# Reordering the stretch between the attention output and the first expert pair of a two-layer decoder

### Which function is being tuned?

```python
for l in range(2):                                  # DEPTH 2, D 1024, 256 tokens
    sh1, sc1, g1, sh2, sc2, g2 = split(silu(c) @ w_ada[l] + b_ada[l], 6)
    u = x * (1 + sc1) + sh1
    y = token_mixer(u, ...)                         # attention branches, ends in "merged @ w_o"
    x = layer_norm(ALPHA * x + (1 + g1) * y)
    u = x * (1 + sc2) + sh2
    scores = sigmoid(u @ w_router)                  # 64 experts, group-limited top 8
    y = sum over the chosen experts of w_e * (silu(u @ w_gate[e]) * (u @ w_up[e])) @ w_down[e]
    y += (silu(u @ w_sg) * (u @ w_su)) @ w_sd       # the shared expert
    x = layer_norm(ALPHA * x + (1 + g2) * y)
```

### Which lines change?

The transposes of tile 0 move into the middle of the last quarter of the output projection. The order on TensorE after it becomes: router and shared expert of tile 0, transposes of tile 1, two of the four column sums, router of tile 1, the other two sums, shared expert of tile 1. `next_reduced` moves to the very end of the layer, and VectorE uses its result between the two tiles of the second norm. Each norm takes up its sums half by half. The splits of x go by tile, the copies on ScalarE and the subtractions on VectorE. VectorE forms the expert weights' splits ahead of the shared expert's product, and half of the first selections ahead of the pass count.

```diff
@@ gpsimd
-                pool.wait_ge(xp0_ready, l + 1)
-                pool.tensor_tensor(xrest, xs[:, :, :], xp[:, 0, :, :], ALU.subtract).then_inc(xr_ready, 1)
-                pool.wait_ge(xp1_ready, l + 1)
-                pool.tensor_tensor(xp[:, 2, :, :], xrest, xp[:, 1, :, :], ALU.subtract).then_inc(xp2_ready, 1)
-                pool.wait_ge(xp2_ready, l + 1)
+                pool.wait_ge(xp2_ready, l * 2 + 2)
@@ tensor
-                    m.then_inc(wo_ready, 1)
+                            if tt and half and t == 3:
+                                transpose_x(1, 0)
+                        m.then_inc(wo_ready, 1)
                 freed += [slot_of(WO_AT) + i for i in range(2)] + [slot_of(WO_AT + 1) + i for i in range(2)]
-                transpose_x(1, 0)
-                for h in range(4):
-                    landed(NEXT_AT + h)
-                    vector_sums(NEXT_AT + h, 2 + h)
-                pe.wait_ge(parts_act, l * 4 + 8)
-                for tt in range(TT):
-                    if tt:
-                        transpose_x(1, 1)
-                        for v in (0, 1):
-                            next_reduced(v)
...
+                router(0)
+                shared_up(0)
+                transpose_x(1, 1)
+                next_sums(0, 3)
+                next_sums(1, 6)
+                router(1)
+                next_sums(2, 0)
+                next_sums(3, 1)
+                shared_up(1)
...
                 pe.wait_ge(emask_ready, l * 2 + 2)
-                pe.wait_ge(red_used, reductions(l + 1))
...
+                pe.wait_ge(parts_act, l * 4 + 8)
                 pe.wait_ge(hs_ready, l + 1)
...
-                pe.wait_ge(pass_ready, l + 2)
...
+                pe.wait_ge(pass_ready, l + 2)     # now behind the first gathers
@@ tensor, end of the layer
+                for v in (0, 1):
+                    next_reduced(v)
@@ scalar
                 norm_sqrt(0, 0)
+                split_first(0)
                 modulate(1, 0)
+                split_second(0)
+                norm_sqrt(0, 1)
+                split_first(1)
+                modulate(1, 1)
                 next_parts(0, half_sums(l, 6))
-                norm_sqrt(0, 1)
-                next_parts(1, half_sums(l, 7))
-                modulate(1, 1)
-                act.wait_ge(x_ready, l * 4 + 4)
-                apply(xp[:, 0, :, :], xs[:, :, :]).then_inc(xp0_ready, 1)
+                split_second(1)
                 act.wait_ge(logits_ready, l * 2 + 2)
                 apply(score ... ACT.Sigmoid)
+                next_parts(1, half_sums(l, 7))
                 act.wait_ge(shgu_ready, l + 1)
                 apply(shs, ps[5][:, :], ACT.Silu).then_inc(shs_ready, 1)
-                act.wait_ge(xr_ready, l + 1)
-                apply(xp[:, 1, :, :], xrest).then_inc(xp1_ready, 1)
@@ vector
+                    summed(0, 0)                  # multiply, add, statistics of one half
+                    statistics(0, summed(0, 1))
+                    normalised(0)
+                    between[0]()
+                    m = summed(1, 0)
+                    between[1]()
+                    m = summed(1, 1)
+                    statistics(1, m)
                     normalised(1)
...
+                norm(0, ..., (lambda: None, lambda: rest(0)))
+                dve.wait_ge(x_ready, l * 4 + 4)
+                third(0)
+                rest(1)
                 modulate(1)
-                next_used(reductions(l + 1), l + 2)
+                third(1)
...
+                norm(1, ..., (lambda: next_used(reductions(l + 1), l + 2), lambda: None))
```

More of the change, by code:

```diff
@@ L101, in expert_gen @@
     return LOADS_AHEAD[slot] + (l + 1) * LOADS_STATIC[slot] + rnd * PER_ROUND + q // 2
-DVE_STEPS = 98
+DVE_STEPS = 106
 FF_COL = 3 * BW
@@ L185, in decoder @@
         z = wide[:, 0:2 * D].rearrange("p (t n) -> p t n", t=TT)
-        xp = wide[:, 0:3 * D].bitcast(BF16).rearrange("p (i t n) -> p i t n", i=3, t=TT)
+        xp = [wide[:, D * i:D * i + D].bitcast(BF16).rearrange("p (t n) -> p t n", t=TT) for i in (0, 2, 1)]
         xrest = wide[:, 3 * D:5 * D].rearrange("p (t n) -> p t n", t=TT)
@@ L280, in x_bank @@
         def x_bank(which, tt):
-            return 0 if which else 4 + 2 * tt
+            return 0 if which else 4 - 2 * tt
         def mask(kind, tt):
@@ L561, in _ @@
                 next_reduced(v)
-            pe.wait_ge(red_used, 1)
             with pe.Fori(0, DEPTH) as l:
@@ L765, in _, with router @@
                                 free(m)
-                    m.then_inc(wo_ready, 1)
+                            if tt and half and t == 3:
+                                transpose_x(1, 0)
+                        m.then_inc(wo_ready, 1)
                 freed += [slot_of(WO_AT) + i for i in range(2)] + [slot_of(WO_AT + 1) + i for i in range(2)]
-                transpose_x(1, 0)
-                for h in range(4):
-                    landed(NEXT_AT + h)
-                    vector_sums(NEXT_AT + h, 2 + h)
-                pe.wait_ge(parts_act, l * 4 + 8)
-                n = SHARED_AT
-                for tt in range(TT):
-                    if tt:
-                        transpose_x(1, 1)
-                        for v in (0, 1):
-                            next_reduced(v)
+                def router(tt):
                     modulated(1, tt)
-                    tokens = slice(tt * P, tt * P + P)
                     for t in range(KT):
-                        m = mm(ps[4][:, tt * NE:tt * NE + NE], uT[:, t, tokens], wrt[:, t, :], t == 0, t == KT - 1)
+                        m = mm(ps[4][:, tt * NE:tt * NE + NE], uT[:, t, tt * P:tt * P + P], wrt[:, t, :], t == 0, t == KT - 1)
                         if freed and t < KT - 1:
@@ L789, in _, with shared_up @@
                     m.then_inc(logits_ready, 1)
+                def shared_up(tt):
                     if tt == 0:
-                        landed(n)
+                        landed(SHARED_AT)
                     for g, bank in enumerate((5, 2)):
@@ L794, in _, with next_sums @@
                             for t in range(KT):
[L795 to L798, removed]
+                                m = mm(ps[bank][:, ft * S + tt * P:ft * S + tt * P + P], gu_view(slot_of(SHARED_AT))[:, g, t, ft:FF:2],
+                                       uT[:, t, tt * P:tt * P + P], t == 0, t == KT - 1)
+                                if freed and t < KT - 1:
+                                    free(m)
+                    if tt:
+                        m.then_inc(shgu_ready, 1)
+                def next_sums(h, bank):
+                    landed(NEXT_AT + h)
+                    vector_sums(NEXT_AT + h, bank)
+                router(0)
[7 more added lines that the diff above has]
+                shared_up(1)
+                freed.extend((slot_of(SHARED_AT), slot_of(SHARED_AT) + 1))
                 pe.wait_ge(emask_ready, l * 2 + 2)
-                pe.wait_ge(red_used, reductions(l + 1))
                 free(mm(ps[7][:, 0:NE], tri_strict, emask[:, 0, :]))
@@ L805, in _ @@
                 mm(ps[7][:, 2 * NE:4 * NE], ones, emask[:, :, :]).then_inc(rank_ready, 1)
-                n += 1
+                n = SHARED_AT + 1
                 pe.wait_ge(ring_full[slot_of(n)], (gens(n)[0] + 1) * 16)
+                pe.wait_ge(parts_act, l * 4 + 8)
                 pe.wait_ge(hs_ready, l + 1)
@@ L815, in _ @@
                 m.then_inc(ring_free[slot_of(n)], 1)
-                pe.wait_ge(pass_ready, l + 2)
[L817 to L821, removed]
+                pe.wait_ge(xp2_ready, l * 2 + 2)
                 def scatter(pairs, q, half):
@@ L839, in gather @@
                             for i in range(3):
-                                m = mm(bank[:, 2 * a * P + tt * P:2 * a * P + tt * P + P], xp[:, i, tt, t:D:KT],
+                                m = mm(bank[:, 2 * a * P + tt * P:2 * a * P + tt * P + P], xp[i][:, tt, t:D:KT],
                                        sel[:, 2 * b:2 * b + 2, tt, :, :], i == 0, i == 2)
@@ L851, in _ @@
                 pe.wait_ge(xg_dve, first + 2 * l + 2)
+                pe.wait_ge(zeroed, l * 2 + 2)
+                pe.wait_ge(pass_ready, l + 2)
                 apart(pe)
+                end = pe.value_load(passi[0:1, 0:1], min_val=1, max_val=4 * DEPTH)
                 with pe.Fori(base * ROUNDS, end * ROUNDS) as rnd:
@@ L931, in _, with next_parts @@
             apply(sd[:, :], cT[:, 0:TT]).then_inc(sts_ready, 1)
-            def next_parts(v, sums):
+            def next_parts(v, sums, banks=((3, 6), (0, 1))):
                 for half in range(2):
                     act.wait_ge(ada_ready, sums + half + 1)
-                    apply(parts[v][:, half * 512:half * 512 + 512], ps[2 + 2 * v + half][:, :]).then_inc(parts_act, 1)
+                    apply(parts[v][:, half * 512:half * 512 + 512], ps[banks[v][half]][:, :]).then_inc(parts_act, 1)
             for v in (0, 1):
-                next_parts(v, 2 * v)
```

(67 more changed lines are left out.)

### Where does the old version spend its time?

How to read it: one execution, slowest core, us unless ns; L and a number is a source line. 1 busy time by engine, 2 the same in 40 slices (tenths; PEclk the granted TensorE clock), 3 DMA queues, 4 the chain that set the end, 5 groups by cost and what they waited for, 6 DMA issues and landing times.

```text
span 1671.6 us, 26249 instructions
## 1 busy us (share of the span) xinstructions
PE 1585.4 (95%) x9912; PEld 825.6 (49%) x9912; DVE 532.0 (32%) x1258; ACT 408.7 (24%) x781; POOL 45.2 (3%) x49
## 2 busy tenths in 40 slices
PE   5999999989999999999969999999899999999995
PEld 3477767653334444444335776748444433344442
DVE  0012332343333333333332133334233333332335
ACT  1102230212222222222220222312222222222222
POOL 2000000110000000000020000002000000000000
PEclk8999999989999999999979999998999999999997
DMA  9941774649999999999974247537699999999992
GB/s 334 350 151 59 278 268 146 256 180 422 422 422 422 421 422 421 422 421 422 392 260 159 101 151 266 188 145 308 270 421 422 421 422 421 422 422 422 422 422 106
DMA packets 116102, 535.10 MB, mean 320 GB/s; under 512 B 8928, under 2 KB 8976, under 8 KB 66128
## 3 DMA queue, kind: packets, MB, share of 16 engines
q1 hardware_dynamic: 114096, 529.46, 79.0%
q0 software_dynamic: 1952, 4.93, 1.0%
HBM read 533.31 MB, written 1.05 MB: 320 GB/s over the span
## 4 chain that ended last, share of the span: by engine, by line
PE 89%; DMA 5%; DVE 3%; issue 2%; SPq 1%; ACT 1%; DVEq 0%; PEldq 0%; ACTq 0%
PE ps L510 85%; DMA ring<-in_w_exp_up 4%; PE ps L879 2%; DMA cst<-in_constants 1%; SPq L393 1%; PE ps L705 1%; DVE mid L1279 0%; PE ps L578 0%; DVE wide L1201 0%; ACT mid L927 0%; DVE wide L1189 0%; DVE wide L1187 0%; ACT wide L927 0%; PE ps L906 0%; PE ps L880 0%
## 5 line engine op out<-in xcount | busy, mean ns | idle before, releaser
L510 PE MATMUL ps<-ring,mid 128*64 128x512 f32 (+1 forms) x2208 | 526.6, 598 | 17.8 <-DMA ring<-in_w_exp_up 8.0
L510 PEld LDWEIGHTS ps<-ring,mid 128*64 128x64 f32 (+1 forms) x2208 | 184.2, 141 | 345.6 <-issue 344.6
L510 PE MATMUL ps<-ring,small 128*32 128x512 f32 x2048 | 233.0, 595 | 0.0
L510 PE MATMUL ps<-uT,ring 128*128 128x256 f32 (+1 forms) x1024 | 212.8, 367 | 0.5 <-ACT wide L927 0.5
L510 PEld LDWEIGHTS ps<-uT,ring 128*128 128x128 f32 x1024 | 179.8, 199 | 28.2 <-issue 7.7
L927 ACT ACTIVATE small<-ps 128x256 f32<-128x256 f32 (+2 forms) x160 | 58.0, 363 | 421.3 <-PE ps L510 309.4
L510 PEld LDWEIGHTS ps<-mid,wide 128*128 128x128 bf16 x1632 | 112.7, 149 | 86.5 <-issue 79.1
L1333 DVE SCALAR_TENSOR_TENSOR wide<-ps,wslot,wide 128x512 f32<-128x512 f32 x128 | 96.1, 751 | 166.3 <-ACT wide L927 166.3
L927 ACT ACTIVATE wide<-ps,wslot 128x512 bf16<-128x512 f32 x128 | 88.0, 687 | 241.4 <-PE ps L510 241.4
L510 PE MATMUL ps<-mid,wide 128*128 128x128 bf16 x1632 | 130.2, 231 | 5.8 <-DVE mid L1295 5.8
L510 PEld LDWEIGHTS ps<-ring,small 128*32 128x32 f32 x2048 | 60.0, 110 | 119.1 <-issue 114.8
(11 more groups left out here) (145 smaller groups left out, 891.4 us busy)
## 6 DMA issues: line engine op xcount, KB each, us to landing
ring<-in_w_exp_gate SPq DMA_DIRECT2D x128, 1024.0 KB, 14.3
ring<-in_w_exp_up SPq DMA_DIRECT2D x128, 1024.0 KB, 16.2
ring<-in_w_exp_down SPq DMA_DIRECT2D x128, 1024.0 KB, 16.0
ring<-in_w_ada SPq DMA_DIRECT2D x56, 1024.0 KB, 7.9
ring<-in_w_in SPq DMA_DIRECT2D x40, 1024.0 KB, 13.8
ring<-in_w_o SPq DMA_DIRECT2D x8, 1024.0 KB, 13.4
ring<-in_w_br_fox SPq DMA_DIRECT2D x4, 1024.0 KB, 14.7
ring<-in_w_br_dil SPq DMA_DIRECT2D x4, 1024.0 KB, 6.7
```

The source lines that it names most:

```text
L510: return nc.tensor.matmul(dst, lhsT, rhs, start=start, stop=stop, **kw)
```

### What were the times without the change?

| | before |
|---|---|
| time, median of 3 | 1681.42 us (1680.21 to 1682.46) |
| profiled execution, its own time | 1673.71 us |
| its span | 1671.6 us |
| TensorE (PE) busy | 1585.4 us, 95% |
| VectorE (DVE) busy | 532.0 us, 32% |
| ScalarE (ACT) busy | 408.7 us, 24% |
| GpSimd (POOL) busy | 45.2 us, 3% |
| HBM read and written | 320 GB/s over the span |
| mean granted clock of TensorE | 0.97 |

### What was expected?

It took TensorE and VectorE's routing chain to set the pace in turn, DMA the expert stage; 7.5 us a layer, 15 us in all, less about 3 us at layer ends, gave 12 us net: 1669 us, between 1662 and 1677 us.

### Faster or slower?

About level: a run takes 0.39% less time than it did.

| | before | after |
|---|---|---|
| time, median of 12 each | 1680.56 us (1676.81 to 1682.79) | 1673.43 us (1669.05 to 1678.51) |
| ratio to before | | 0.9961, 95% interval 0.9948 to 0.9974 |
| profiled execution, its own time | 1673.71 us | 1674.35 us |
| its span | 1671.6 us | 1672.7 us |

The changed kernel is 7.1 us faster, 0.39%.

What follows compares the result with a forecast made beforehand.

Steps and rivals of the forecast that it cites:

- The reductions leave the stretch: Ahead of tile 1's router, between attention and experts: the reductions, 7.66 us, no longer run there.
- Two of the four column sums leave the stretch: Between output projection and experts: two of the four column sums leave, about 3.5 us.
- Tile 1's score: Score of tile 1 in layer 0: at about 330 us instead of 337.27 us, 7 us earlier.
- The new wait, 5 us: Tile 0's shared expert: asks for weights about 2 us behind the output projection, a new wait of about 5 us.
- The gathers, 2 to 3 us: Gathers behind the down matmuls: no longer wait for selections behind them, worth 2 to 3 us more.
- 7.5 us a layer at the first pair: First expert pair: gains 7.5 us a layer, 15 us in all, and the whole expert stage should gain the same.
- The layer end, 1 to 2 us: Reductions beside the first tile's norm: tile 1 ready 1 to 2 us later, about 3 us given back in all.
- The way to the other side: New wait drops the clock, shared expert and sums take twice as long, 10 us a layer: 1688 us; slower, chance 0.08.

### Why the direction and the time came out as forecast, and where the sum was off

**Main cause.** The change gains because the reductions of the next layer's column sums leave the stretch between attention and experts. Put back alone into the changed kernel, they took it from 1673.43 to 1689.67 us; moved alone in the kernel before, they brought 0.75% (ratio 0.9925), 12.6 us. The net gain is only 7.1 us, 0.39%, because of a wait that the change makes. The shared expert of tile 0 now stands 2 us behind the output projection instead of some 10 us, while the ring slots for its weights still come free only when the projection has ended, and TensorE waits 6.04 us a layer. Giving two slots free a quarter of the projection earlier, and nothing else, took the changed kernel to 1652.69 us, ratio 0.984: by the times the wait costs about 20 us, nearly three times what the change gains.

**The time.** The forecast was 1669 us, between 1662 and 1677 us, a gain of 12 us; the changed kernel took 1673.43 us. That this lies in the range is in part luck: the reductions were priced too low, and two column sums that never left the stretch, the new wait and the layer end were all priced too kindly, and these errors partly cancel.

**The reductions leave the stretch: right, and undersized.** The forecast priced them at 7.66 us. Before, the matmuls behind them were slow as well: tile 1's router took 3.66 us instead of 1.99 us and its shared expert 8.78 us instead of 7.81 us. Some 10.3 us a layer went with the change. Not all of it belongs to the reductions: moved alone in the kernel before, with nothing in their place, they left a wait of 1.59 us for ScalarE, a router of 2.55 us and a shared expert of 8.81 us.

**Two of the four column sums leave the stretch: wrong.** They only moved behind tile 1's router. They still run on TensorE ahead of the down matmuls, which is what sets the first pair, so the 3.5 us counted for them were worth nothing there. Tile 1's score came 4.9 us earlier, counted from the start of the output projection, and not 7 us.

**The new wait, 5 us: the mechanism right, the size off.** It is 6.04 us, and the matmuls behind it take 9.29 us instead of 7.75 us, 7.6 us together. With the slots free early, both go and the first pair starts 7.85 us earlier. The forecast had the load go out right behind the projection and TensorE ask 2 us behind it, and so it was; what it had too small is the load itself, 5 us and some latency, where TensorE started 7.4 us after the first of the two issues (311.26 to 318.63 us). From these terms the down matmuls were to start 5 to 6 us earlier, counted from the start of the projection, and it was 3.0 us (67.95 to 64.94 us).

**The gathers, 2 to 3 us: right.** They waited 2.92 us for VectorE before and nothing now. The forecast named the selections that they waited for; what had made these late was GpSimd, whose subtraction of 4.06 us held up one of VectorE's that takes 0.29 us. With the splits' subtractions on VectorE alone the kernel before took 1674.25 us, ratio 0.9972. What the forecast left out is what came behind: TensorE idles 3.07 us ahead of the first pair instead of 2.02 us, and the pair's first matmuls take 9.95 us instead of 8.78 us at the lower clock (0.76 around them against 0.84 before). The longer idle time fits the read of the pass count, which TensorE now makes behind the gathers and made ahead of them before: behind VectorE's last copy it is 2.02 us to the first matmul instead of 0.97 us. No run moved that read alone. The slow matmuls are no fixed cost: with the same code there, other kernels took 8.5 to 10.1 us. So the 6.1 us by which the gathers of layer 0 start earlier are 5.1 us at its first pair and 3.9 us at its second.

**7.5 us a layer at the first pair: too much.** The first pair of layer 0 starts 5.1 us earlier, that of layer 1 6.8 us (84.74 to 77.93 us from the start of the projection). The stage does follow the first pair: its stream still runs at 422 GB/s.

**The layer end, 1 to 2 us: right for tile 1, incomplete for the layer.** Tile 1 is ready 1.4 us later, but the next projection starts 2.4 us later, since ScalarE's table load now lies ahead of tile 0's modulation. The forecast put the cost down to the reductions. They cost VectorE a wait of 0.52 us; what costs most is the new order of the norm. With the norm in the order of before and the reductions still there, the projection started 1.8 us earlier and the kernel took 1668.23 us, an interval that overlaps that of the changed kernel. With the reductions moved there alone, in the old order, the next projection started 16.4 us behind VectorE's first multiplication, against 16.1 to 16.3 us before.

**The way to the other side**, a clock that falls at the new wait and makes the shared expert and the sums take twice as long, was seen in part. The clock did fall, but only the 64 matmuls behind the wait were slowed, by a fifth, and the sums and the shared expert of tile 1 ran at full speed (3.64 and 7.81 us).

**What stays open.** From layer 0's output projection to the end of the span the two profiled executions differ by only 1.8 us (1392.2 to 1390.4 us), the times by 7.1 us (4.4 to 8.7 us by the interval). By the marks, the second expert pairs of both layers come 9.5 us earlier together, and the layer ends take about 4 us back. Another 4.5 us is lost in layer 1's input projections, 94.1 us instead of 89.6 us, in part at a clock of 0.93 from 901 to 949 us; the other kernels spent 89.5 to 91.3 us there, so that some 3 us of it look like chance of the one execution. The gain of the early slots is about 20 us in the times and 16 to 18 us in the marks of the first and second pairs. The transposes within the projection, the first norm by halves and the weights' splits ahead of the shared expert's product were not run alone.

### What carries over to other kernels?

When work is pulled forward behind a stage, ask when the buffer that its operands are loaded into comes free. Here the release stayed at the end of the projection while the use moved from 10 us behind it to 2 us, and that cost about 20 us where the whole change gained 7. A release belongs behind the last use, not behind the stage. Count a piece of work as gone only if it leaves the path to the next thing that is waited for; work that merely changes places on the same engine is still there. And look at what a piece of work covers before it is taken out: with the reductions gone and nothing in their place, a wait of 1.59 us for ScalarE came to light.

### What did the runs show of the hardware?

- TensorE, busy for the whole stretch by the records, can run it at the lower clock: 32 records with one moving column took 7.66 us in a stretch of 11 us, all of it busy, with a granted clock of 0.64, and 7.77 us at the layer end and when they were put back behind the sums. The matmuls next behind them were slow as well (9.07 us instead of 7.81 us).
- GpSimd's subtractions stretched small VectorE instructions until they were over themselves: 4.13 us for 0.29 us, 3.99 us for 0.22 us, 2.69 us for 0.29 us, each ending 0.08 to 0.15 us behind GpSimd's. A copy that narrows to bfloat16, 0.23 us alone, took 1.43 us in the kernel before beside GpSimd's memset of 1.38 us, which has no input.
- A wait of 6.04 us for a load cost TensorE 7.6 us, the rest by the clock behind it (0.83).
